# Experts with 64 slots: the low rows' products added to the high rows' in the bank before silu, product and turn

## The edit

A small chunk's gate and up products are no longer copied whole, turned and added in one. ScalarE copies the bank (all 128 rows) as fp32r; one matmul against `low_to_high` (an identity in rows 64 to 127, 64 columns) adds the low rows to rows 0 to 63 of the bank in place. Silu and the product with up then work on the banks (128 x 512, as for the larger experts; rows 64 to 127 are not used afterwards), and four transposes turn the product into bank 6. The parts after that (rounding to high, subtraction to low) read bank 6. Silu of a small chunk moves behind the cut of half h + 7, the product on VectorE moves from the next position into its own, and the last position's turn comes behind its down products of the position before.

```diff
@@ tiles
-        fold = sb("fold", [P, SMALL])
+        low_to_high = sb("low_to_high", [P, SMALL], F32R)
...
-        gate_s, up_s = small_parts[:, 0:FCH], small_parts[:, FCH:2 * FCH]
-        sil_s = small_parts[:, 2 * FCH:2 * FCH + FT * SMALL].rearrange("p (f t) -> p f t", f=FT)
-        hid_s = small_parts[:, 3 * FCH:3 * FCH + FT * SMALL].rearrange("p (f t) -> p f t", f=FT)
+        sil_s, hid_s = small_parts[:, 0:FCH], small_parts[:, FCH:2 * FCH]
...
-        at_s = [at_hi[:, :, P:2 * P]] * (N_SEQ - 1) + [at_hi[:, :, 0:P]]
+        small_places = [at_hi[:, :, P:2 * P], at_hi[:, :, 0:P]]
+        at_s = [small_places[i == N_SEQ - 2] for i in range(N_SEQ)]
+        low_s = [small_places[i == N_SEQ - 2] for i in range(N_SEQ)]
...
@@ ScalarE
-                    act.wait_ge(hid_s_done, N_SEQ // 2 * r + N_SMALL[i] + 1)
-                    nc.scalar.activation(at_s[i][:, :, 0:SMALL], hid_s, ACT.Copy).then_inc(x2_hi_done, 1)
+                    act.wait_ge(small_turned, N_SEQ // 2 * r + N_SMALL[i] + 1)
+                    nc.scalar.activation(at_s[i][:, :, 0:SMALL],
+                                         bank[6][:, :].rearrange("p (f t) -> p f t", f=FT)[:, :, 0:SMALL],
+                                         ACT.Copy).then_inc(x2_hi_done, 1)
+
+            def low_products(i, b, done):
+
+                nc.scalar.activation(low_s[i], bank[b][:, :].rearrange("p (f n) -> p f n", f=FT),
+                                     ACT.Copy).then_inc(done, 1)
...
-                if i and SEQ[i - 1][0] == "B":
+                if i:
                     x2_hi(r, i - 1)
                 cut_ahead(4)
-                if i and SEQ[i - 1][0] == "S":
-                    x2_hi(r, i - 1)
...
-                    nc.scalar.activation(gate_s, bank[GATE][:, :], ACT.Copy).then_inc(gate_read, 1)
+                    low_products(i, GATE, gate_low)
...
                 if kind == "S":
+
+                    act.wait_ge(gate_whole, n_small + 1)
                     act.wait_ge(w_used, h + 4)
-                    nc.scalar.activation(up_s, bank[UP][:, :], ACT.Copy).then_inc(up_copied, 1)
+                    low_products(i, UP, up_low)
                 if i:
                     cut_ahead(7)
                 if kind == "S":
-                    act.wait_ge(gate_turned, n_small + 1)
-                    nc.scalar.activation(sil_s, bank[6][:, 0:FT * SMALL].rearrange("p (f t) -> p f t", f=FT),
-                                         ACT.Silu).then_inc(sil_s_done, 1)
+                    if n_small:
+                        act.wait_ge(hid_s_done, n_small)
+                    nc.scalar.activation(sil_s, bank[GATE][:, :], ACT.Silu).then_inc(gate_read, 1)
...
@@ VectorE
-                dve.wait_ge(up_turned, N_SEQ // 2 * r + N_SMALL[i] + 1)
-                dve.wait_ge(sil_s_done, N_SEQ // 2 * r + N_SMALL[i] + 1)
-                nc.vector.tensor_tensor(hid_s, bank[6][:, FT * SMALL:2 * FT * SMALL].rearrange("p (f t) -> p f t", f=FT),
-                                        sil_s, ALU.mult).then_inc(hid_s_done, 1)
+                n = N_SEQ // 2 * r + N_SMALL[i]
+                if n:
+                    dve.wait_ge(small_turned, n)
+                dve.wait_ge(gate_read, N_SEQ * r + i + 1)
+                dve.wait_ge(up_whole, n + 1)
+                nc.vector.tensor_tensor(hid_s, bank[UP][:, :], sil_s, ALU.mult).then_inc(hid_s_done, 1)
...
-                if i and SEQ[i - 1][0] == "B":
+                if i:
                     x2_lo(r, i - 1)
-                elif i:
-                    small_product(r, i - 1)
                 cut_ahead(4)
-                if i and SEQ[i - 1][0] == "S":
-                    x2_lo(r, i - 1)
...
-                if i == N_SEQ - 1:
-                    small_product(r, i)
-                    x2_lo(r, i)
                 if i:
                     cut_ahead(7)
+                if kind == "S":
+                    small_product(r, i)
+                if i == N_SEQ - 1:
+                    x2_lo(r, i)
...
@@ TensorE
-            def turn_small(src, at, done):
-
-
+            def add_low(r, i, b, copied, done):
+
+                pe.wait_ge(copied, N_SEQ // 2 * r + N_SMALL[i] + 1)
+                nc.tensor.matmul(bank[b][0:SMALL, :], low_to_high[:, :], low_s[i],
+                                 start=False, stop=True, skip_group_check=True).then_inc(done, 1)
+
+            def turn_small(r, i):
+                pe.wait_ge(hid_s_done, N_SEQ // 2 * r + N_SMALL[i] + 1)
                 for f in range(FT):
-                    last = nc.tensor.matmul(bank[6][:, at + f * SMALL:at + (f + 1) * SMALL], src[:, f * P:(f + 1) * P],
-                                            fold[:, :], start=True, stop=True)
-                last.then_inc(done, 1)
-
-            def turn_up(r, i):
-
-                pe.wait_ge(sil_s_done, N_SEQ // 2 * r + N_SMALL[i] + 1)
-                pe.wait_ge(up_copied, N_SEQ // 2 * r + N_SMALL[i] + 1)
-                turn_small(up_s, FT * SMALL, up_turned)
+                    last = nc.tensor.transpose(bank[6][:, f * P:(f + 1) * P], hid_s[:, f * P:(f + 1) * P], ident[:, :])
+                last.then_inc(small_turned, 1)
...
                     elif i:
-                        turn_up(r, i - 1)
+                        turn_small(r, i - 1)
...
                 if kind == "S":
-                    pe.wait_ge(gate_read, N_SEQ * r + i + 1)
-                    turn_small(gate_s, 0, gate_turned)
-                if i == N_SEQ - 1:
-                    down_of(r, i - 1, lambda: turn_up(r, i))
+                    add_low(r, i, GATE, gate_low, gate_whole)
+                    down_of(r, i - 1, lambda: add_low(r, i, UP, up_low, up_whole))
...
                     position(r, i)
+                turn_small(r, N_SEQ - 1)
                 pe.wait_ge(x2_done, N_SEQ * (r + 1))
                 down_of(r, N_SEQ - 1)
```

More of the change, by code:

```diff
@@ L305, in build_encoder @@
         gate_read, prod_done, prod_turned = sem("gate_read"), sem("prod_done"), sem("prod_turned")
-        up_copied, gate_turned, up_turned = sem("up_copied"), sem("gate_turned"), sem("up_turned")
-        sil_s_done, hid_s_done = sem("sil_s_done"), sem("hid_s_done")
+        gate_low, up_low = sem("gate_low"), sem("up_low")
+        gate_whole, up_whole = sem("gate_whole"), sem("up_whole")
+        hid_s_done, small_turned = sem("hid_s_done"), sem("small_turned")
         x2_hi_done, x2_done = sem("x2_hi_done"), sem("x2_done")
@@ L1353, in _ @@
             dve.wait_ge(consts, 6)
-            nc.vector.tensor_tensor(fold[:, :], ident[:, 0:SMALL], ident[:, SMALL:P], ALU.add).then_inc(folded, 1)
+            nc.vector.tensor_copy(low_to_high[:, :], ident[:, SMALL:P]).then_inc(folded, 1)
             nc.vector.memset(one_col[:, B_HEADS:B_HEADS + 1], 1.0)
@@ L1614, in x2_lo @@
                 else:
-                    dve.wait_ge(hid_s_done, N_SEQ // 2 * r + N_SMALL[i] + 1)
-                    nc.vector.tensor_tensor(at_s[i][:, :, SMALL:P], hid_s, at_s[i][:, :, 0:SMALL].bitcast(F32),
-                                            ALU.subtract).then_inc(x2_done, 1)
+                    nc.vector.tensor_tensor(at_s[i][:, :, SMALL:P],
+                                            bank[6][:, :].rearrange("p (f t) -> p f t", f=FT)[:, :, 0:SMALL],
+                                            at_s[i][:, :, 0:SMALL].bitcast(F32), ALU.subtract).then_inc(x2_done, 1)
             def big_product(r, i):
```

## The program it belongs to

```python
def swiglu(h, wg, wu, wd):
    return (jax.nn.silu(h @ wg) * (h @ wu)) @ wd

def moe_swiglu(x, w_router, w_gate, w_up, w_down):      # 256 tokens, top 2 of 8 experts
    ...
    def expert_block(args):
        idx, e = args
        xb = t[idx]
        return swiglu(xb, w_gate[e], w_up[e], w_down[e])   # 1024 -> 3584 -> 1024, float32
    ...
```

## Baseline

| | us |
|---|---|
| median of 3 runs | 1425.1 |
| the profiled execution's own time | 1425.25 |
| its span | 1423.0 |
| PE busy | 1358.1 (95%) |
| PEld busy | 1133.4 (80%) |
| DVE busy | 1172.3 (82%) |
| ACT busy | 980.9 (69%) |
| DMA | 431.08 MB |

### Its profile

The page is one execution under the profiler, slowest core; times in us unless marked ns, Lnnn a source line. Parts: engine busy times, 40 slices in busy tenths (PEclk is TensorE's granted clock), DMA queues, the critical chain, the costliest instruction groups (busy, mean ns, idle before and its releaser), DMA issues.

```text
span 1423.0 us, 17766 instructions
## 1 busy us (share of the span) xinstructions
PE 1358.1 (95%) x6909; PEld 1133.4 (80%) x6909; DVE 1172.3 (82%) x1055; ACT 980.9 (69%) x992; POOL 47.0 (3%) x54
## 2 busy tenths in 40 slices
PE   7969999999897879999999999999999999999996
PEld 7947888888696578888888888888888888888884
DVE  6476555555657679899999899999899999899997
ACT  6475633433634566788888788888778788788884
POOL 1040000000001110000000000000000000000000
PEclk9999999999999899999999999999999999999998
DMA  7604555555360356999999999999999999999991
GB/s 271 215 1 163 181 200 200 187 179 192 118 237 31 136 197 246 384 409 421 414 388 414 366 420 415 413 383 421 368 410 417 413 392 410 381 401 412 420 421 70
DMA packets 83695, 431.08 MB, mean 303 GB/s; under 512 B 6780, under 2 KB 9892, under 8 KB 40596
## 3 DMA queue, kind: packets, MB, share of 16 engines
q1 hardware_dynamic: 82644, 426.82, 76.2%
q0 software_dynamic: 960, 3.05, 0.6%
HBM read 428.53 MB, written 1.05 MB: 302 GB/s over the span
## 4 chain that ended last, share of the span: by engine, by line
PE 82%; DVE 11%; ACT 4%; issue 2%; DMA 0%; SPq 0%; DVEq 0%; ACTq 0%
PE bank L1771 19%; PE bank L1773 19%; PE bank L1772 19%; PE bank L2166 9%; PE bank L2167 9%; DVE w_lo L1070 5%; PE bank L2216 3%; ACT w_hi L617 2%; PE bank L2137 1%; PE bank L2146 1%; DVE per_group L1211 1%; DVE arena L1207 1%; PE bank L2209 1%; PE bank L1921 1%; PE bank L1880 0%
## 5 line engine op out<-in xcount | busy, mean ns | idle before, releaser
L1070 DVE TENSOR_TENSOR w_lo<-raw,w_hi 128x2048 fp32r<-128x2048 f32 (+2 forms) x238 | 532.3, 2268 | 44.7 <-ACT w_hi L617 44.4
L617 ACT ACTIVATE w_hi<-raw 128x2048 fp32r<-128x2048 f32 (+2 forms) x238 | 446.4, 1902 | 123.7 <-PE bank L1773 123.2
L1070 DVE TENSOR_TENSOR w_lo<-arena,w_hi 128x2048 fp32r<-128x2048 f32 x168 | 378.9, 2286 | 15.7 <-ACT w_hi L617 15.5
L617 ACT ACTIVATE w_hi<-arena 128x2048 fp32r<-128x2048 f32 x168 | 318.0, 1916 | 50.2 <-PE bank L1773 50.0
L1771 PE MATMUL bank<-w_hi,act_hi 128*128 128x512 f32 (+1 forms) x792 | 311.8, 394 | 5.6 <-DVE act_lo L1186 4.1
L1773 PE MATMUL bank<-w_hi,act_lo 128*128 128x512 f32 (+1 forms) x792 | 306.8, 387 | 0.0
L1772 PE MATMUL bank<-w_lo,act_hi 128*128 128x512 f32 (+1 forms) x792 | 306.1, 387 | 0.0
L1771 PEld LDWEIGHTS bank<-w_hi,act_hi 128*128 128x128 f32 x792 | 150.2, 190 | 37.0 <-DVE act_lo L1186 5.0
L2166 PE MATMUL bank<-w_hi,act_hi 128*128 128x512 f32 x448 | 178.4, 398 | 0.0
L2167 PE MATMUL bank<-w_lo,act_hi 128*128 128x512 f32 x448 | 175.1, 391 | 0.0
L1773 PEld LDWEIGHTS bank<-w_hi,act_lo 128*128 128x128 f32 x792 | 150.0, 189 | 30.8
(11 more groups left out here) (244 smaller groups left out, 1424.0 us busy)
## 6 DMA issues: line engine op xcount, KB each, us to landing
arena<-in_moe_w_down_dram SPq DMA_DIRECT2D x58, 1024.0 KB, 8.1
raw<-in_moe_w_gate_dram SPq DMA_DIRECT2D x57, 1024.0 KB, 7.6
raw<-in_moe_w_up_dram SPq DMA_DIRECT2D x57, 1024.0 KB, 7.7
arena<-in_moe_w_gate_dram SPq DMA_DIRECT2D x55, 1024.0 KB, 7.5
arena<-in_moe_w_up_dram SPq DMA_DIRECT2D x55, 1024.0 KB, 7.8
raw<-in_moe_w_down_dram SPq DMA_DIRECT2D x54, 1024.0 KB, 8.0
raw<-in_ffn_w_gate_dram SPq DMA_DIRECT2D x14, 1024.0 KB, 5.7
raw<-in_ffn_w_up_dram SPq DMA_DIRECT2D x14, 1024.0 KB, 5.4
```

Of the source, the lines that this page charges most:

```text
L617: nc.scalar.activation(w_hi[:, ring, :, 0:width], src[:, :, 0:width], ACT.Copy).then_inc(cut_hi, 1)
L1070: nc.vector.tensor_tensor(w_lo[:, ring, :, 0:width], raw_at(h)[0][:, :, 0:width], w_hi[:, ring, :, 0:width].bitcast(F32), ALU.subtract).th ...
```

## On the chip

The kernel now needs 0.59% less time.

| | before | after |
|---|---|---|
| first set of runs, median | 1426.0 us (6 runs) | 1418.05 us (6 runs, 1413.51 to 1421.48) |
| ratio, 95% interval | | 0.9941 [0.9919, 0.9963] |
| the changed kernel run again | 1425.6 us (11 runs) | 1415.1 us (6 runs, 1414.54 to 1417.74) |
| ratio, 95% interval | | 0.9919 [0.9904, 0.9934] |
| span of the profiled execution | 1423.0 us | 1412.1 us (its own time 1414.95) |

A forecast was written before the change was run, and what follows sets the result against it. The prediction took TensorE to bound the experts' stage, with VectorE close behind. From 1425.1 us it took 25 saved on small chunks, added 1.5 for the last chunk and 4.5 given back: 1406 us, between 1399 and 1414 in 8 cases of 10.

The forecast's parts named there:

- TensorE's saving of 0.90 us for each small chunk: Experts' stage, TensorE: 1.80 us removed and 0.90 added per small chunk, saving 25 us over 28 chunks.
- The last chunk's turn, rounding and subtraction laid open, 1.5 us: End of the experts' stage: the last chunk's turn, rounding and subtraction are not covered, once 1.5 us more.
- VectorE's product grows by 0.27 us a chunk: Experts' stage, VectorE: a small chunk's product grows from 128x256 to 128x512, 7.4 us more work in all.
- I give back 4.5 us: Experts' stage: 4.5 us added for gaps between TensorE and VectorE at 99% and for weights having to come faster.
- VectorE 819 us against TensorE 826: Experts' stage of about 850 us: forecast busy time after the change, VectorE rising from some 812 us.
- The weights must come 3% faster: Experts' stage, transfers: weights must come 3% faster than 403 to 406 GB/s; covered by the 4.5 us given back.
- The other side: Rival, experts' stage: VectorE's 38 us idle is hand-over and stays, longer product paid in full, 1432 us; slower given 0.05.

## Review

### Why the prediction missed its size

The forecast was 1406 us, within 1399 to 1414; the changed kernel took 1418.05 us against 1426.0, and when run again 1415.1 against 1425.6. A pair below is one small and one large chunk, about 30 us with 12 halves of weights; 25 of them fill 778.7 of the 1423 us before.

**Main cause.** The change takes the reckoned time from TensorE, but VectorE, which makes the low part of the weights by subtraction and whose work does not shrink, has too little room left. With VectorE relieved in both kernels (it subtracts 384 of every 512 columns) the change was worth 22.8 us over the 25 pairs (776.5 to 753.7 us); with VectorE's work whole it was worth 13.9 us (778.7 to 764.8). In four of seven pairs VectorE is busy from end to end after the change.

**TensorE's saving of 0.90 us for each small chunk** (two groups of turns at 0.84 us and a lost 0.06 each, against two matmuls at 0.23 and four transposes at 0.44): right. Measured with VectorE relieved: 22.8 / 25 = 0.91 us.

**The last chunk's turn, rounding and subtraction laid open, 1.5 us:** right in size. In the trace after, the last turn begins at 1392.18 us and the next matmul, which waits for the subtraction, at 1393.77, 1.6 us later. With VectorE relieved the stretch from the last large chunk's product to the end went from 63.8 us to 62.7; the last three chunks are small and at 0.90 us each would have saved 2.7, so about 1.6 were added, as a remainder of single profiles. With VectorE's work whole the stretch grew, from 65.9 to 68.3 us; that belongs to the next point but one.

**VectorE's product grows by 0.27 us a chunk:** right as work, and right that it is not simply added to the time. The kernel before with only its product of a small chunk made twice as long (128x512) took no longer than noise (ratio 1.0007 [0.9992, 1.0021], 25 pairs 778.7 us either way). On the changed kernel, with the product back at its old width, the 25 pairs took 762.1 us against 764.8: 2.7 us.

**"I give back 4.5 us" for two engines at 99%:** this is the step that failed; the term was a guess with no row behind it, and it was too small. The loss to VectorE is the length without relief less the length with it. In the 25 pairs that is 2.17 us before and 11.06 after, 8.89 more; from there to the end 2.12 before and 5.57 after, 3.45 more. Together 12.3 us where 4.5 stood. The spans of the profiled executions close: 22.8 + 1.1 gained on TensorE, 12.3 given back, and 0.6 more ahead of the pairs, where no small chunk is worked yet: 11.0 against 1423.0 - 1412.1 = 10.9. With 12.3 in place of 4.5 the forecast of 1406 becomes 1414; run again, the kernel took 1415.1.

The error in it was to compare the engines over the whole stage (VectorE 819 us against TensorE 826). The pairs are unequal: before the change VectorE was already busy for 30.89 us of the pair of 31.08 and 31.43 of that of 31.85, because subtractions for an expert's output and input rows and the adding up of its results fall there, while in another TensorE needed 33.68 against 29.82. Room in one pair helps another little: only what the four halves between the engines hold is carried over. Taking for each of the seven pairs the larger of TensorE less 0.90 and VectorE plus 0.27 gives 30.64 + 31.70 + 30.07 + 32.78 + 31.16 + 30.06 + 29.17 = 215.6 us, 3.8 less than the 219.4 before; measured were 215.6. Over all 25 pairs the same rule gives 763.9 us against 764.8 measured. The agreement has luck in it (one of the seven took 0.7 us more than the rule gives, another 0.1 more, and the other five 0.1 to 0.2 less), but the estimate was to be had from the trace before.

The Trainium skill's page "Perfetto Trace Analysis", section "Identifying the Most-Contended Engine", takes the engine with the highest occupancy as the most contended one, but judges TensorE's headroom by the arithmetic rate it reaches and by its weight loads, not by its matmuls' busy time; section "Optimization Strategy" adds that the most contended engine may change between the regimes of one kernel. The trace agrees: TensorE reads as busy for 31.60 us of a pair for which 30.96 are enough with VectorE relieved, and the regimes here are single pairs of about 30 us. Before the change TensorE had the highest occupancy in six of the seven; after it VectorE is busy throughout four.

**The weights must come 3% faster:** they can, and they set nothing here. The changed kernel with VectorE relieved worked through the same 12.6 MB (12 halves of 1.05 MB) a pair in 30.1 us on average, against 30.6 with VectorE's work whole, and in 28.7 us in its shortest pair; TensorE had no gap in any of them.

**The other side** (VectorE's idle time is hand-over and stays, 1432 us): fell. VectorE's idle time in the stage was slack that the longer product could use up. A trace of this rival is left in one pair of seven: after the change it takes 31.32 us with VectorE idle for 1.67, waiting for a cut on ScalarE (1.93 us) that itself waited 2.18 us for TensorE, where a gather of 1.78 us had come in between. With the product of a small chunk at its old width this pair stayed (31.37), with VectorE relieved by only 1.6 us a pair (480 of every 512 columns) it fell to 30.73. The three pairs of this kind account for 2.6 of the 11.1 us that the relief gave the changed kernel; how much of that is hand-over is not shown.

### What to carry to other kernels

Where two engines take turns in being the limit, work the forecast out for each repeating unit of the schedule as the larger of the two, and add these up; here the sums over the whole stage (TensorE 826 us, VectorE 819) showed no loss at all, and the pairs showed most of it. Before shortening the leading engine's work, look for units in which the second is already busy from end to end: what is saved there is not saved. To price a change on one engine apart from the other, relieve the other by the same amount in both kernels and compare those two. Do not take a busy matmul engine for one that nothing holds up: in the 25 pairs it was busy for 759.3 us, and for 753.7 with the same work and VectorE relieved.

### What the runs showed of the hardware

- VectorE's instructions take less than they last when they stand without a gap: a subtraction of 128x2048 lasts 2.28 us by itself, but three in a row last 6.68, as each begins 2.20 after the one before; a product of 128x512 lasts 0.68 us, and the next begins 0.60 us after its start. VectorE in the changed kernel, a stretch without idle time (timeline; start us, us):

```profile
1255.66 0.68 DVE L1635 TENSOR_TENSOR arena<-bank,arena 128x512 f32<-128x512 f32 x1
1256.26 6.68 DVE L1080 TENSOR_TENSOR w_lo<-raw,w_hi 128x2048 fp32r<-128x2048 f32 x3
1262.87 0.68 DVE L1624 TENSOR_TENSOR at_lo<-bank,at_hi 128x512 fp32r<-128x512 f32 x1
1263.47 2.28 DVE L1080 TENSOR_TENSOR w_lo<-raw,w_hi 128x2048 fp32r<-128x2048 f32 x1
1265.67 0.74 DVE L1608 SCALAR_TENSOR_TENSOR arena<-bank,rt,arena 128x512 f32<-128x512 f32 x1
1266.33 6.68 DVE L1080 TENSOR_TENSOR w_lo<-arena,w_hi 128x2048 fp32r<-128x2048 f32 x3
1272.93 0.68 DVE L1618 TENSOR_TENSOR arena<-bank,arena 128x512 f32<-128x512 f32 x1
```

- The Trainium skill's page "VectorE: DVE Perf Modes", section "The TRN2 errata — SBUF-src ops pay a fixed extra latency per instruction", gives (N + 151) / 0.96 ns for a float32 tensor_tensor add of N elements, 2291 ns for 2048 and 691 for 512. The trace agrees to 1 or 2% for the subtractions and products here (2.28 us, and 0.68 us with one operand in a bank); in a row they come 0.08 us closer.
- The transfers showed 421 to 422 GB/s as the mean of many pairs in every kernel and no more, also in pairs where a steady 12.6 MB in 29.2 us would need 431; the buffers for the weights (eight halves in turn) can carry the difference over from slower pairs.
- The Trainium skill's page "DMA: Bandwidth & Descriptors", section "Measured (HBM→SBUF, 128 partitions, SWDGE, issued from GpSimd)", has 425 GB/s for a transfer of 16 MB and 341 for one of 1 MB, for a core that streams alone. The 421 here are near the first, with transfers of 1 MB each from a hardware queue, several under way at a time.
